# Order of the first phase: the gate half ahead of keys, queries and values, tables and weight scalings moved, and the first pass's late finishes on other units

**Profiler page.** How to read it: one execution, slowest core, us unless ns; L and a number is a source line. 1 busy time by engine, 2 the same in 40 slices (tenths; PEclk the granted TensorE clock), 3 DMA queues, 4 the chain that set the end, 5 groups by cost and what they waited for, 6 DMA issues and landing times.

```text
span 2998.2 us, 57136 instructions; the slowest of 8 cores (2992.6 to 2998.2 us)
## 1 busy us (share of the span) xinstructions
PE 2916.5 (97%) x20256; PEld 1454.5 (49%) x20256; DVE 1320.4 (44%) x2548; ACT 1463.6 (49%) x1801; POOL 141.7 (5%) x240
## 2 busy tenths in 40 slices
PE   5899999999999999999999999899999999999998
PEld 2444555555555554555555555544444444444443
DVE  5756555555555575344343434555112131312126
ACT  3465777777777656777777777833000000000013
POOL 1000000000000110000000000100000000000000
PEclk9899999999999999999999999999999999999999
DMA  9726546454564712532322323433953526273645
GB/s 197 156 59 167 129 127 149 108 152 109 142 148 114 120 28 45 99 65 42 61 42 47 59 44 57 113 125 104 165 84 59 91 43 108 38 113 56 99 101 167
DMA packets 55788, 294.85 MB, mean 98 GB/s; under 512 B 6368, under 2 KB 6496, under 8 KB 34656
## 3 DMA queue, kind: packets, MB, share of 16 engines
q0 software_dynamic: 30096, 162.02, 33.2%
q1 hardware_dynamic: 25424, 129.17, 13.0%
HBM read 430.10 MB, written 23.07 MB: 151 GB/s over the span
## 4 chain that ended last, share of the span: by engine, by line
PE 94%; DVE 2%; issue 1%; DMA 1%; ACT 1%; POOL 0%; DVEq 0%; SPq 0%; ACTq 0%; POOLq 0%
PE ps L579 20%; PE ps L413 17%; PE ps L440 14%; PE ps L437 14%; PE ps L598 10%; PE ps L398 9%; PE ps L351 2%; PE ps L538 2%; PE ps L543 2%; PE ps L362 2%; DMA oacc<-pos 1%; PE ps L329 1%; PE ps L443 1%; PE ps L311 0%; POOL fin L1294 0%
## 5 line engine op out<-in xcount | busy, mean ns | idle before, releaser
L742 ACT ACTIVATE eb<-ps,sm 128x1024 bf16<-128x1024 f32 x896 | 947.8, 1111 | 189.1 <-PE ps L398 189.1
L1091 DVE TENSOR_TENSOR oacc<-ps,oacc 128x387 f32<-128x387 f32 x720 | 326.8, 509 | 633.7 <-PE ps L413 633.7
L413 PEld LDWEIGHTS ps<-kvb,eb 128*128 128x128 bf16 x8192 | 465.8, 98 | 225.4 <-issue 222.9
L413 PE MATMUL ps<-kvb,eb 128*128 128x129 bf16 x8192 | 558.2, 221 | 9.0 <-DVE oacc L1091 3.9
L398 PE MATMUL ps<-qt,kvb 64*128 64x512 bf16 x2048 | 314.4, 382 | 9.8 <-ACT eb L742 8.3
L819 ACT ACTIVATE sgt<-ps 128x512 f32<-128x512 f32 x44 | 26.3, 597 | 497.0 <-PE ps L579 496.9
L440 PE MATMUL ps<-wk,xc 128*128 128x512 bf16 x1024 | 241.2, 379 | 0.0
L437 PE MATMUL ps<-xc,rows 128*128 128x512 bf16 x1024 | 241.2, 379 | 0.0
L440 PE MATMUL ps<-wv,xc 128*128 128x512 bf16 x960 | 226.8, 379 | 0.0
L437 PE MATMUL ps<-xc,wk 128*128 128x512 bf16 x960 | 226.8, 379 | 0.0
L398 PEld LDWEIGHTS ps<-qt,kvb 64*128 64x128 bf16 x2048 | 61.3, 94 | 229.0 <-issue 228.0
(11 more groups left out here) (255 smaller groups left out, 3051.4 us busy)
## 6 DMA issues: line engine op xcount, KB each, us to landing
xc<-x_t POOLq DMA_DIRECT2D x120, 512.0 KB, 9.8
rows<-x_rows SPq DMA_DIRECT2D x33, 1024.0 KB, 9.8
oacc<-w_down POOLq DMA_DIRECT2D x8, 2048.0 KB, 25.0
qt<-x_rows SPq DMA_DIRECT2D x15, 1024.0 KB, 4.9
tabr<-w_gu POOLq DMA_DIRECT2D x15, 1024.0 KB, 10.3
krope<-w_gu POOLq DMA_DIRECT2D x15, 1024.0 KB, 10.3
onb<-x_rows SPq DMA_DIRECT2D x14, 1024.0 KB, 11.3
eb<-w_gu POOLq DMA_DIRECT2D x14, 1024.0 KB, 10.5
```

The source lines that it names most:

```text
L413: ins = e.matmul(ps[:, b, c:c + 129], eb[:, B % 2, i, a * 128:(a + 1) * 128], vb[:, s % 2, 2 * half + i, h, 0:129], start=first and a % 3 ...
L742: e.activation(eb[:, B % 2, i, :], ps[:, 2 * i:2 * i + 2, :].rearrange("p a b -> p (a b)"), AF.Exp, scale=0.125 if n < 2 else rk[:, c:c + ...
L1091: e.tensor_tensor(dst, ps[:, 4 + i, 0:w], dst, ALU.add).then_inc(s_oa, 1)
```

**Timings so far.**

| what | value |
|---|---|
| median of 3 runs | 3002.86 us (3002.31 to 3003.39) |
| the profiled execution, its own time | 2999.77 us |
| its span on the slowest core (3) | 2998.2 us |
| busy: PE, VectorE, ScalarE | 2916.5, 1320.4, 1463.6 us |
| chain that ended last | PE 94%, VectorE 2%, issue 1%, DMA 1%, ScalarE 1% |
| a group of 16 matmuls of 512 columns at full clock, issue to end | 3.62 us |
| gate half starts; value half starts; first value matmul of attention | 108.40; 165.19; 243.52 us |
| one angle pass on VectorE; one sine on ScalarE | 0.69 to 1.23; 1.15 us |
| one gain of four slices; one rope | 1.14; 2.7 us |
| casting load of a whole weight (2048 KB), issue to landing | 16.2 us |

**Computes.**

```python
h = rmsnorm(x, pre_mix_g)                       # S=8192, D=2048
q, k, v, gu, gv = split(h @ w_in)               # 1024 columns each
q, k = rope(q), rope(k)
out = (softmax(q1 k1^T/8) - lam * softmax(q2 k2^T/8)) v      # 8 heads, no mask
attn = rmsnorm(out, subln_g) * (1 - lambda_init)
u, v2 = gelu(gu), layernorm(gelu(gv), ln_g, ln_b)
gmlp = u * (W_s v2 + b)                          # 128x128 per group, chunks of 128 rows
x = x + rmsnorm(concat(attn, gmlp) @ w_out, post_mix_g)
x = x + rmsnorm((silu(h2 @ w_gate) * (h2 @ w_up)) @ w_down, post_ffn_g)   # h2 = rmsnorm(x, pre_ffn_g)
```

**Change tried.** The gate half's first four groups (tokens of xc0) run as soon as four row tiles are turned; the other four tiles are turned behind them, then come the other twelve gate groups (now ordered by token half inside each weight), the value half, and only then keys, both halves of queries, and values of the first step. The rotary angle passes stand between gate groups 7 and 15 and behind, all sines ahead of the value half; their buffers are now wv, wk and wq. Gains of wv, wk and wq are spread over the tiles of the value half. The last four finishes of the first pass move from units 0 to 3 of step 16 to units 3 to 6. One weight of step 16 is loaded as a whole and not in four pieces.

```diff
-        return {"V": i, "K": 4 + i, "Q": 8 + 4 * qc + i}[kind]
+        return {"K": i, "Q": 4 + 4 * qc + i, "V": 12 + i}[kind]
     if n < 16:
         return 16 + 8 * (n - 1) + {"K": i, "V": 4 + i}[kind]
     if n == 16:
@@ -163,7 +163,6 @@
     oflat = flat(oacc)
...
-    tabB = [ebf[:, 0:2048].bitcast(F32), ebf[:, 2048:4096].bitcast(F32), kvb[:, 2048:4096].bitcast(F32),
-            kvb[:, 6176:8224].bitcast(F32)]
+    quarters = lambda w: [flat(w).bitcast(F32)[:, i * 1024:(i + 1) * 1024] for i in range(4)]
+    halves = lambda w: [flat(w).bitcast(F32)[:, i * 2048:(i + 1) * 2048] for i in range(2)]
+    tabO, tabs = quarters(wv), [quarters(wk), quarters(wq)]
     lamv, lamt = krope[:, 0, 0:256], krope[:, 0, 256:320]
     onf = flat(onb).bitcast(F32)
-    own_cos, own_sin = onf[:, 0:1024], onf[:, 1024:2048]
-    xrow = [rows[:, 0, :], rows[:, 1, :], flat(xc1)[:, 0:4096].bitcast(F32), flat(xc1)[:, 4096:8192].bitcast(F32),
-            rows[:, 0, :], rows[:, 1, :], flat(qt)[:, 4096:8192].bitcast(F32), rows[:, 0, :]]
+    xrow = [rows[:, 0, :], rows[:, 1, :]] + halves(xc1) + halves(wk) + halves(wq)
...
+    START_BANK = [6, 7, 0, 1, 2, 3, 6, 7, 0, 1, 2, 3, 4, 5, 6, 7]
+    FIN0 = [124, 125, 126, 127, 131, 132, 133, 134]
...
+        def start_group(kind, i, qc=0):
+
+            j = chunk_group(kind, 0, i, qc)
+            b = START_BANK[j]
+            if j < 2:
+                e.wait_ge(s_xe1 if j else s_xe0, 8)
+            elif j < 6:
+                e.wait_ge(s_gv, 13 + b)
+            elif j in (12, 13):
+                e.wait_ge(s_yt, NT)
+            else:
+                e.wait_ge(s_pe, j - 5 if j < 12 else j - 7)
             for k in range(KC):
-                e.wait_ge(s_wvg, k + 1)
-                for t in range(4):
-                    ins = e.matmul(ps[:, t, :], xc0[:, k, t * 128:(t + 1) * 128], wv[:, k, :], start=k == 0, stop=k == KC - 1)
+                if kind == "V":
+                    if i == 0:
+                        e.wait_ge(s_wvg, k + 1)
+                    ins = e.matmul(ps[:, b, :], xc0[:, k, i * 128:(i + 1) * 128], wv[:, k, :], start=k == 0, stop=k == KC - 1)
+                elif kind == "K":
+                    if i == 0:
+                        e.wait_ge(s_wkg, k + 1)
+                    ins = e.matmul(ps[:, b, :], wk[:, k, i * 128:(i + 1) * 128], xc0[:, k, :], start=k == 0, stop=k == KC - 1)
+                else:
+                    if i == 0 and qc == 0:
+                        e.wait_ge(s_wqg, k + 1)
+                    ins = e.matmul(ps[:, b, :], wq[:, k, i * 128:(i + 1) * 128], xbuf[qc][:, k, :], start=k == 0, stop=k == KC - 1)
+            ins.then_inc(s_pg, 1)
...
+        def gate_first(k0, k1):
+
+            for k in range(k0, k1):
+                e.wait_ge(s_gwg[0], k + 1)
+                for G in range(4):
+                    ins = e.matmul(ps[:, G, :], slotA[:, k, G * 128:(G + 1) * 128], xc0[:, k, :], start=k == 0, stop=k == KC - 1)
                     if k == KC - 1:
-                        ins.then_inc(s_pg, 1)
-
-        def start_keys(k0, k1):
-            for k in range(k0, k1):
-                e.wait_ge(s_wkg, k + 1)
-                for h in range(4):
-                    ins = e.matmul(ps[:, 4 + h, :], wk[:, k, h * 128:(h + 1) * 128], xc0[:, k, :], start=k == 0, stop=k == KC - 1)
-                    if k == KC - 1:
-                        ins.then_inc(s_pg, 1)
-
-        def start_queries(qc, h):
-            g = chunk_group("Q", 0, h, qc)
-            b = h if qc == 0 else 6 + h % 2
-            if qc == 0:
-                e.wait_ge(s_pe, h + 1)
-                if h == 0:
-                    e.wait_ge(s_rbe, 1)
-            else:
-                e.wait_ge(s_xe1 if h % 2 else s_xe0, 8)
-                if h >= 2:
-                    e.wait_ge(s_pe, g - 1)
+                        ins.then_inc(s_gm, 1)
+
+        def gate_columns(G):
+            a, tc, fcl = G // 8, G // 4 % 2, G % 4
+            w = slotB if a else slotA
+            e.wait_ge(s_gr, G - 3)
             for k in range(KC):
-                if qc == 0 and h == 0:
-                    e.wait_ge(s_wqg, k + 1)
-                ins = e.matmul(ps[:, b, :], wq[:, k, h * 128:(h + 1) * 128], xbuf[qc][:, k, :], start=k == 0, stop=k == KC - 1)
-            ins.then_inc(s_pg, 1)
-
-        def gmlp_bank_free(G):
-            if G < 4:
-                e.wait_ge(s_pe, 9 + G)
-                e.wait_ge(s_rbe, 2)
-            elif G < 20:
-                e.wait_ge(s_gr, G - 3)
-            else:
-                e.wait_ge(s_gv, G - 19)
-
-        def gate_columns(G):
-            a, fcl, tc = G // 8, G // 2 % 4, G % 2
-            w = slotB if a else slotA
-            gmlp_bank_free(G)
-            for k in range(KC):
-                if G % 8 == 0:
-                    e.wait_ge(s_gwg[a], k + 1)
-                if G == 1 and k == 0:
+                if G == 8:
+                    e.wait_ge(s_gwg[1], k + 1)
+                if G == 4 and k == 0:
...
-            w = rows_w if half else slotA
-            gmlp_bank_free(G)
...
         e.wait_ge(s_const, 32)
         for t in range(4):
             own_turn(t)
-        start_values()
-        start_keys(0, 8)
+        e.wait_ge(s_xe0, 4)
+        e.wait_ge(s_xe1, 4)
+        gate_first(0, 8)
         r_rows(0)
-        start_keys(8, 16)
-        start_queries(0, 0)
-        start_queries(0, 1)
-        own_turn(4)
-        start_queries(0, 2)
-        own_turn(5)
-        start_queries(0, 3)
-        own_turn(6)
-        own_turn(7)
+        gate_first(8, 16)
+        for t in range(4, 8):
+            own_turn(t)
         r_rows(1)
-        for G in range(16):
+        for G in range(4, 16):
             gate_columns(G)
         for t in range(NT):
             value_columns(t, 0)
@@ -487,15 +478,22 @@
                 spatial_bias()
             if t >= 2:
                 spatial(t - 2)
-        start_queries(1, 0)
+        start_group("K", 0)
         spatial(NT - 2)
-        start_queries(1, 1)
-        start_queries(1, 2)
+        start_group("K", 1)
+        start_group("K", 2)
         spatial(NT - 1)
-        start_queries(1, 3)
-        e.wait_ge(s_gv, 16)
+        start_group("K", 3)
+        for qc in range(2):
+            for h in range(4):
+                start_group("Q", h, qc)
+        start_group("V", 0)
+        start_group("V", 1)
+        e.wait_ge(s_pe, 12)
         scores(0)
-        e.wait_ge(s_yt, NT)
+        start_group("V", 2)
+        start_group("V", 3)
+        e.wait_ge(s_pe, 16)
         e.wait_ge(s_ones, 1)
...
-        e.activation(own_sin, tabA[0], AF.Sin, scale=sgn, bias=sgn_hpi).then_inc(s_osin, 1)
+        def gelu_u(G):
+            a, tc, fcl = G // 8, G // 4 % 2, G % 4
+            e.wait_ge(s_gr, G + 1)
+            e.activation(uT[4 * a + fcl][:, tc * 512:(tc + 1) * 512], [rt1, rt2][G % 2], AF.Gelu).then_inc(s_gu, 1)
+
         r_cols(0)
+        r_rows_out(0)
+        own_square(4)
+        own_square(5)
+        half_slices(4)
+        gelu_u(0)
+        gelu_u(1)
+        own_square(6)
+        half_slices(5)
+        gelu_u(2)
+        own_square(7)
+        half_slices(6)
+        gelu_u(3)
+        half_slices(7)
+        r_cols(1)
         e.wait_ge(s_lamd, 2)
         e.activation(lamexp, lamdot, AF.Exp).then_inc(s_lame, 1)
-        for t in range(4):
-            evict_values(0, t, t)
-        r_rows_out(0)
-        table_sines(0, tabA)
-        evict_raw("K", 0, 0, 4)
-        evict_raw("K", 0, 1, 5)
-        evict_raw("K", 0, 2, 6)
-        evict_raw("K", 0, 3, 7)
-        own_square(4)
-        own_square(5)
-        evict_raw("Q", 0, 0, 0)
-        evict_raw("Q", 0, 1, 1)
-        half_slices(4)
-        own_square(6)
-        half_slices(5)
-        evict_raw("Q", 0, 2, 2)
-        half_slices(6)
-        evict_raw("Q", 0, 3, 3)
-        own_square(7)
-        half_slices(7)
-        r_cols(1)
         r_rows_out(1)
-        for G in range(16):
-            e.wait_ge(s_gr, G + 1)
-            fc, tc = G // 2, G % 2
-            if fc == 4 and tc == 0:
-                e.wait_ge(s_tb, 2)
-            e.activation(uT[fc][:, tc * 512:(tc + 1) * 512], [rt1, rt2][G % 2], AF.Gelu).then_inc(s_gu, 1)
-            if G == 7:
-                table_sines(1, tabB)
+        e.wait_ge(s_const, 32)
+        for G in range(4, 16):
+            if G == 8:
+                e.wait_ge(s_oang, 1)
+                e.activation(tabO[1], tabO[1], AF.Sin, scale=-1.0, bias=hpi).then_inc(s_osin, 1)
+                e.wait_ge(s_oang, 2)
+                e.activation(tabO[0], tabO[0], AF.Sin, scale=sgn, bias=sgn_hpi).then_inc(s_osin, 1)
+            gelu_u(G)
+        table_sines(0, tabs[0])
+        table_sines(1, tabs[1])
         for t in range(NT):
             for half in range(2):
                 G = 16 + 2 * t + half
@@ -753,8 +746,14 @@
             e.activation(frstd[:, w:w + 4], frstd[:, w:w + 4], AF.Exp, scale=-0.5).then_inc(s_frs, 1)
 
         for h in range(4):
```

(264 more changed lines are left out.)

7 lines of the change are left out of this document (removed).

**Effect.** Run time stayed within half a per cent, down by 0.45%.

The changed kernel takes 2989.16 us against 3003.03 us (medians of six runs each), a ratio of 0.9955 with a 95% interval of 0.9943 to 0.9968: 13.9 us faster, inside the range that was forecast.

The account below looks back on a forecast made before the run. TensorE was taken to bound the kernel nearly throughout. A net 7 to 10 us before the first value matmul plus most of 3.7 and 0.8 us at step 16 made about 12 us: 2991 us, between 2981 and 3000.

Parts of the forecast that it names:

- 20 us of waits: Before the first value matmul: TensorE waits removed, for scaled wv, scaled wq and row scales, about 20 us.
- 16 to 18 us added: Before the first value matmul: new TensorE waits, at turning tiles 4 to 7 and in the value half, 16 to 18 us.
- Gains follow the fourth row tile at once, and the 9.4 us wait goes: Ahead of the first projection: the 9.4 us wait for scaled wv, behind VectorE's angle passes and lambda sums, goes.
- The first four row tiles were taken as unchanged: At the start: turning the first four tiles already cost 11.0 us; no term for a change there.
- The 6.7 us for scaled wq and the 3.7 us of row scales go: In the projections: waits of 6.7 us for scaled wq and 3.7 us ahead of the gate half go, as queries come late.
- 8 to 10 us of waits for turning row tiles 4 to 7: Second four row tiles: some 3.5 us a tile against about 1 us of matmul, so TensorE stands 8 to 10 us.
- Four microseconds of clock come back: Projections from about 65 us, back to back: half of some 8 us lost to clock 0.80 in two stretches returns.
- The value half loses 5 to 6 us to ScalarE's late first gelu and 3 more at the end: Value half: first gelu at about 126 us, TensorE ready at 108, costs 5 to 6 us; last spatial mixings some 3.
- 7 to 10 us earlier at the first value matmul: Start of attention: net of waits and clock removed less waits added, first value matmul 7 to 10 us earlier.
- The moved finishes give back most of 3.7 + 0.8 us: First units of step 16: finishes moved away, so most of the 3.7 and 0.8 us held by VectorE's copies returns.

**Why the prediction was right, and where its steps missed.**

The main cause of the 14.0 us is that VectorE's list and the load queue were cleared at two places where TensorE stood behind them; the new order of projections, which is most of the diff, gained nothing by itself. The first place is the start of the first projection, where eleven angle passes of the rotary table stood in VectorE's list ahead of the first weight scaling and a 512 KB load ahead of two row loads; the second is the first units of step 16, where VectorE finished the first pass. With the own angle passes and the position load put back ahead of the first gains the kernel took 3000.8 us, 11.9 us more than the changed one (2988.9 us); 5.2 us of that came with the load alone. With only the late finishes put back at the first units of step 16 it took 2994.2 us, 5.3 us more. With both back it took 3006.1 us, 17.2 us more, and 3.2 us more than the kernel before (3002.9 us). So: 11.9 + 5.3 gained, 3.2 given back by the rest. Each of these figures is certain to some 2 us only, as the kernel before itself took 3001.2 to 3002.9 us from batch to batch and the changed kernel ran in one batch only.

The forecast was 2991 us, between 2981 and 3000, and faster by over 0.2% at 0.80; measured were 2989.16 us. That the total came so near is partly luck: gains that the sum lacked (the load, some 5 us, and more than forecast from the finishes) and losses that it lacked (5.4 us at the bias add, and no clock coming back where 4 us were forecast) nearly cancelled. The sum itself did not quite close either: 20 us of waits and 4 of clock less 16 to 18 us added is 6 to 8 us, and it was carried on as 7 to 10. Step by step:

- **Gains follow the fourth row tile at once, and the 9.4 us wait goes.** Right: TensorE's wait for the first scaled slices is 1.2 us now. With the passes and the load back it was 7.7 us.
- **The first four row tiles were taken as unchanged.** Missed. The diff also moves a 512 KB load of positions from ahead of rows 2 and 3 to behind them. The fourth turn starts at 24.70 instead of 29.29 us, and with that load alone put back the kernel took 2994.1 us, 5.2 us more (two runs). The sum had no term for it. The same idle was in the trace of before, as waits of the turns of up to 5.4 us, and was read there as the price of turning row tiles. That reading also gave the first four tiles 11.0 us; 0.8 us of it lie at one of the second four.
- **The 6.7 us for scaled wq and the 3.7 us of row scales go.** Half right. The first is gone; the second came back as 3.5 us ahead of gate group 4, because the second half's row scales hang on the last row tile in either order.
- **8 to 10 us of waits for turning row tiles 4 to 7.** Too much: 1.3 + 3.8 + 1.5 = 6.5 us. With the 3.5 us of row scales, which the forecast took as gone, TensorE stands 10.0 us there.
- **Four microseconds of clock come back.** Missed. Outside its waits TensorE took 193.8 us up to the first value matmul of attention before (243.5 less 49.7) and 194.4 us after (237.4 less 43.0), on the slowest core of each. The granted clock was low in other stretches, not in fewer: behind the new waits of 4.5 and 5.4 us a group of sixteen matmuls took 6.18 and 5.13 us, where 3.62 is usual, at a granted clock of 0.57 and 0.69.
- **The value half loses 5 to 6 us to ScalarE's late first gelu and 3 more at the end.** The mechanism was right, the place and the composition off. The last angle pass ended at 118.2 us, not 122, and the gelu came at 121.8 us, not 126; TensorE was ready for the value half at 103.9 us, not 108, and the late gelu cost it 4.5 us. No 3 us came at the end (1.6 us there, as before). In their place stood 5.4 us at the first spatial mixing, which the sum did not have: the bias add stands in VectorE's list behind the norm of tile 1, and that hangs on ScalarE. With the add one tile earlier the kernel took 2985.0 us, 3.9 less; 3.15 us of the wait came back at the second spatial mixing. With eight of the second table's eleven angle passes left out the gelu came at 117.6 us and the kernel took 2984.5 us, but the wait for the bias add grew to 7.2 us.
- **7 to 10 us earlier at the first value matmul.** Too much: 5.2 us as the mean of eight cores, 6.2 us between the slowest ones.
- **The moved finishes give back most of 3.7 + 0.8 us.** Right cause, size too small by the reading of the row. The listed wait fell from 3.7 to 0.4 us, and the 0.8 us beside it stayed; the kernel gained 5.3 us. A unit with a finish and a rope cost VectorE 8.26 us of list against 6.56 us on TensorE, and the stall shows only in part as idle ahead of the matmuls, in part inside them (1.64 us in place of 1.08). Counted from start to start, the stall there is 6.4 us with the finishes in the first units and 1.0 us with them moved.

ScalarE's chain in the value half, seven microseconds a tile, holds two table loads of 1.28 us each in the trace. The Trainium skill, ScalarE: Activation LUTs, section What ACT_TABLE_LOAD costs, gives about 1283 ns for the load itself and a drain of some 1380 ns beside it for every switch to another set of functions. This trace repeats the first, 1.28 us; but the load follows the sine ahead of it at once and the gelu its load (sine from 119.39 to 120.52, load at 120.54, gelu at 121.84 us), so no drain is seen beside it, and the measurement decides here.

Not settled: the pair of profiles differs by 10.6 us in span, the runs by 14.0. The profiled execution of before (2999.77 us) was itself 3.1 us under the median of its runs, and the trace of one execution can't say where. So the loss by the new order has two sizes: 3.2 us by the runs (3.9 against the kernel before of the same batch), and 7.1 us at the first value matmul by the profiled executions. Which part of the order costs it was not isolated; with finishes, passes and load back TensorE's waits up to that matmul are 5.3 us longer than in the kernel before (55.3 against 50.0 us, means of eight cores), and the two waits of the value half, 4.5 and 6.4 us there, are new. Nor was it tried how much of the gain the old order would have had with the passes and the load moved in it; its first rope reads the table at 72.1 us, that of the new order only behind the value half.

**What to carry to other kernels.**

Ask of each list, VectorE's and the load queue's alike, what stands ahead of the first thing TensorE needs: eleven passes and one 512 KB load, whose results the changed kernel first reads at 80.7 us, 53 us after its first projection matmul, cost 11.9 us ahead of it, while the reordering of every projection by itself made the kernel slower. Compare VectorE's whole list per unit with TensorE's unit time before placing occasional work; each unit above the pace costs nearly the full difference (four units of 8.26 us against 6.56 us cost 6.4 us), and it is measured from start to start, not by the idle column. After moving work ahead of a phase, follow the first item that hangs on the late engine through the in-order lists of the others, as a small add (1.2 us) behind such an item held TensorE for 5.4 us. Run the changed kernel again beside every batch of experiments, as well as the one before: the kernel before moved by 1.7 us between batches, which is as much as some of the parts that were to be told apart.

**What was not expected of the hardware.**

A 512 KB load issued between 1 MB loads delayed the two behind it by 3.9 us (15.5 to 19.4 us from issue to landing, medians of the two on core 0), and on the eight cores the turn of the fourth row tile by 5.6 us (24.0 to 29.6 us, means).

The FFN starts with a wait of 2.5 to 2.7 us in every kernel here, and what follows it differs between cores of one execution. On core 1 the changed kernel went on at full clock, the one with the finishes back did not:

```profile
2077.65 1.89 PE L577 MATMUL ps<-qt,tabr 128*128 128x512 bf16 x8 [2.49 <-DVE kvb L1172]
2079.38 1.89 PE L577 MATMUL ps<-kvb,tabr 128*128 128x512 bf16 x8
```

```profile
2081.41 2.84 PE L577 MATMUL ps<-qt,tabr 128*128 128x512 bf16 x8 [2.49 <-DVE kvb L1172]
2084.05 2.67 PE L577 MATMUL ps<-kvb,tabr 128*128 128x512 bf16 x8
```

From the start of the first group to the start of the third this is 5.14 us at a granted clock of 0.67, against 3.45 us at 1.00: 1.69 us more. A core lost either nothing or 1.5 to 1.7 us. It lost them on four of eight cores of the kernel before, on four after, on all eight with the finishes back, on all eight with finishes, passes and load back, and on six with the bias add moved. The same wait thus costs 0 or up to 1.7 us, and differences of that size between single profiles say nothing about a change. The Trainium skill, TensorE: Matmul & The Clock Gate, Part 1: The HAM clock gate, says that the gate's watch on activity runs free of the kernel's start, so the point of transition depends on where in it the matmuls fall. That cores of one execution differ at the same wait fits this; no run shows where the watch stood.
